# Attention of one encoder step: bias, scale and maximum in one operation, own banks for turned cache keys and pairs' results, four turned buffers

## The chip, the cores and the metric

The kernel runs on one core of a Trainium2 chip. Five engines, each with its own in-order queue, work side by side and wait for each other by semaphores: TensorE (PE in the profile; its weight loads are PEld), VectorE (DVE), ScalarE (ACT), GpSimd (POOL) and SyncE (SP), which here issues the transfers. The metric is the device time of one execution in microseconds.

## The reference

One layer of a streaming encoder, for 1024 prompt frames and for 8 streams of 16 new frames. A projection feeds two branches, attention and a gated delta rule; both are merged, projected, and followed by an MLP. The change lies in attention alone. It has 8 heads of 64 and a learned bias by clipped relative distance. Prompt queries in chunks of 64 see their own chunk and the 8 before it; the decode queries of a stream see its 512 cached keys and its own 16 new ones:

```
sc  = q @ k.T * 64 ** -0.5 + rel_bias[clip(distance, -128, 128)]   # -inf outside the band
p   = softmax(sc)
out = p @ v
```

Everything is in float32.

## The kernel before

The stages run one behind the other: input norm, input projection, attention (`stage_attention`, L538), delta rule, tail with merge and MLP. Each is a block of engine programs, and the next begins when all of them are done.

Attention works in units. A block b of 128 prompt queries has eight units, one per head, with n = min(b + 1, 5) tiles of 128 keys; behind them comes one decode unit, stream b, in which all 8 heads' 16 queries fill the 128 rows, with 4 tiles of cached keys and one of new keys. So there are 8 blocks of 9 units, 72 in all. A unit of a full block is 128 x 640 scores.

A unit goes through these steps, in a loop over steps `st` written out for each engine (L736, L835, L956):

- TensorE makes the scores of two heads at a time at an even head (`scores_pair`), one head in each of the two buffers `S[0]`, `S[1]`; the decode unit's scores (`scores_stream`) need the stream's cached keys turned.
- VectorE's `soft` (L768) adds the bias: the far columns, where the distance is clipped, by scale and one number per head (L779), the two near tiles by scale and a bias matrix (L782); in full blocks a small memset masks 64 rows of 64 columns (L790); then the negated maximum of the row (L811).
- ScalarE takes the exp with that maximum and sums the row (L745).
- VectorE's `recip` (L813) inverts the sum and scales the row, one step later.
- TensorE transposes the row, three steps later, into the one bank pair `TR` (`turn`, kind "P", L915); ScalarE copies it to one of two buffers `pt` (L734).
- TensorE multiplies with the values, four steps later, for two heads in a row (`values_pair`, L937) into `O[0]` and `O[1]`, or for the stream (L952); VectorE's `out` (L823) copies the result away five steps later.

`TR` is also used for two side works: the cached keys of a stream, eight transposes at a time, twice a block (kind "K", L925), and the turned result of a decode unit (kind "X", L919). All users of `TR` take turns in one written order (`jobs`, L613), and each waits for ScalarE's copy of the one before.

In a step VectorE does `soft`, then `recip` of the unit before, then `out`; TensorE does scores, prompt values, the turns, decode values; ScalarE does the copies out of `TR`, then exp. Before the loop values, keys and conv tails are transposed into token order and staged, and the bias matrix is made by a transfer and 32 small matmuls. SP then loads cached keys and values of the streams (two buffers each, 1 MB a load) and writes the new keys and values to their outputs (L659 to L667); the staged keys lie in the memory of the delta rule's result (`k_out`, L566). GpSimd does nothing in the loop.

Of the kernel before, what the change touches and what calls it, by code (L numbers as in the profile page):

```python
# [20 lines left out]
P = 128  # L21
# [516 lines left out]
def stage_attention(env):  # L538
# [14 lines left out]
    rb_in, ext_out, hank_in, sb_in, picked = sems(env, "a", "rb_in", "ext_out", "hank_in", "sb_in", "picked")  # L553
    ext_made, pre_made, pre_a, pre_d, bias_made, saved = sems(
        env, "a", "ext_made", "pre_made", "pre_read_act", "pre_read_dve", "bias_made", "saved")
    s_made, s_read, s_biased, s_max, p_made, p_scaled = sems(
        env, "a", "s_made", "s_read", "s_biased", "s_max", "p_made", "p_scaled")
    tr_made, tr_read, av_made, av_read, r_made, qd_made = sems(
        env, "a", "tr_made", "tr_read", "av_made", "av_read", "r_made", "qd_made")
    with ExitStack() as c:  # L560
# [8 lines left out]
        bias = sb("bias", [P, AH, 2 * P])  # L569
        bias_s = sb("bias_s", [P, P + TS])  # L570
        bias_own = sb("bias_own", [P, NB * (P + TS)])
        bias_own_b = bias_own[:, 0:NB * P].rearrange("p (b m) -> p b m", m=P)
        bias_own_d = bias_own[:, :].rearrange("p (b m) -> p b m", m=P + TS)[:, :, 0:TS]
        rb, ext = sb("rb", [AH, 2 * NR + 1]), sb("ext", [AH, 3 * P])
# [6 lines left out]
        s = [sb(f"s{i}", [P, KEYS]) for i in range(SR)]  # L581
        nmax, rsum, rinv = sb("nmax", [P, SR]), sb("rsum", [P, SR]), sb("rinv", [P, SR])
        pt = [sb(f"p_t{i}", [P, KEYS]) for i in range(2)]
        so = sb("stream_out", [P, P])
# [28 lines left out]
        def jobs(st):  # L613
            out = []
            if 0 <= st - 3 < NU:
                out.append(("P", st - 3))
            b, h = divmod(st, STEP)
            if b and h == AH - 3:
                out.append(("X", stream(b - 1)))
            if b < NB and h in (AH - 4, AH - 2):  # L620
                out.append(("K", 2 * b + (h == AH - 2)))
            return out

        STEPS = NU + 6
        order = [j for st in range(STEPS) for j in jobs(st)]
        job = {j: n for n, j in enumerate(order)}

        @block.sync
        def _(sp):
# [5 lines left out]
            def load_k(b):  # L635
                if b >= 2:
                    sp.wait_ge(tr_made, job["K", 2 * (b - 2) + 1] + 1)
                sp.dma_start(kc[b % 2][:, :, :], I["cache_attn_k"][0, b].rearrange("(t p) h d -> p t (h d)", p=P)
                             ).then_inc(k_landed[b % 2], 16)

            def load_v(b):
                if b >= 2:
                    sp.wait_ge(av_made, stream(b - 2) + 1)
                sp.dma_start(vc[b % 2][:, :, :], I["cache_attn_v"][0, b].rearrange("(t p) h d -> p t (h d)", p=P)
                             ).then_inc(v_landed[b % 2], 16)
# [9 lines left out]
            for h in range(AH):  # L655
                sp.dma_start(bias_s[h * TS:(h + 1) * TS, :], bias[0:TS, h, 0:P + TS]).then_inc(sb_in, 16)
# [18 lines left out]
        def _(pool):  # L675
# [17 lines left out]
            step(pool.memset(env.pick[:, 31:32], 1.0))  # L693

        def pre_read(eng, n, copy, sem):
# [8 lines left out]
            elif kind == "tail":  # L704
                dst, src = tail_out[:, t * 512:(t + 1) * 512], bank[0:ROWS, :]
            else:
                dst, src = bias[:, 2 * t:2 * t + 2, :].rearrange("p h m -> p (h m)"), bank
# [3 lines left out]
        def _(act):  # L711
# [3 lines left out]
            def tr_out(j):  # L715
                kind, x = j
                act.wait_ge(tr_made, job[j] + 1)
                if kind == "P":
                    n = keys_of(x)[2] * P if prompt(x) else KEYS
                    if x >= 2:  # L720
                        act.wait_ge(av_made, x - 1)
                    dst, src = pt[x % 2][:, 0:n], TR[:, 0:n]
                elif kind == "X":
                    b = x // STEP
                    turned = TR[:, 0:P].rearrange("p (j w q) -> p j w q", w=2, q=TS)
                    act.activation(env.oa[0:64, :, TP + TS * b:TP + TS * (b + 1)], turned[0:64, :, 0, :], ACT.Copy)
                    dst, src = env.oa[64:P, :, TP + TS * b:TP + TS * (b + 1)], turned[64:P, :, 1, :]
                else:
                    b, half = divmod(x, 2)
                    if b >= 2:  # L730
                        act.wait_ge(s_made, stream(b - 2) + 1)
                    dst = kt[b % 2][:, 2 * half:2 * half + 2, :].rearrange("p a b -> p (a b)")
                    src = TR[:, :]
                act.activation(dst, src, ACT.Copy).then_inc(tr_read, 1)  # L734

            for st in range(STEPS):  # L736
                for j in jobs(st):
                    tr_out(j)
                if st < NU:
                    n = keys_of(st)[2] * P if prompt(st) else KEYS  # L740
                    act.wait_ge(s_max, st + 1)
# [3 lines left out]
                    act.activation(x, x, ACT.Exp, bias=nmax[:, st % SR:st % SR + 1],  # L745
# [3 lines left out]
        def _(dve):  # L749
            dve.wait_ge(rb_in, 16)  # L750
            dve.tensor_copy(ext[:, 0:2 * P], rb[:, 1:2 * NR + 1]).then_inc(ext_made, 1)
            dve.tensor_copy(ext[:, 2 * P:3 * P], rb[:, 2 * NR:2 * NR + 1].to_broadcast([AH, P])
                            ).then_inc(ext_made, 1)
# [8 lines left out]
            dve.memset(bias[0:64, :, P + 64:2 * P], NEG).then_inc(bias_made, 1)  # L762
            dve.wait_ge(bias_made, 2)

            biased = 0
            n_qd = 2

            def soft(u):  # L768
                nonlocal biased
# [3 lines left out]
                if u >= SR:  # L773
                    dve.wait_ge(tr_made, job["P", u - SR] + 1)
                if prompt(u):
                    b, h, n, _ = keys_of(u)
                    W, near = n * P, min(n * P, 2 * P)
                    if W > near:
                        dve.tensor_scalar(x[:, 0:W - near], ps[:, 0:W - near], SC, bias[:, h, 0:1],  # L779
                                          ALU.mult, ALU.add).then_inc(s_biased, 1)  # L780
                        biased += 1
                    dve.scalar_tensor_tensor(out=x[:, W - near:W], in0=ps[:, W - near:W], scalar=SC,  # L782
                                             in1=bias[:, h, 2 * P - near:2 * P], op0=ALU.mult,
                                             op1=ALU.add).then_inc(s_read, 1)
                    dve.wait_ge(s_read, u + 1)
                    if W > near:
                        dve.wait_ge(s_biased, biased)
                    if n == 5:

                        dve.memset(x[64:P, 0:64], NEG).then_inc(s_biased, 1)  # L790
                        biased += 1
                        dve.wait_ge(s_biased, biased)
                else:
                    W, b = KEYS, u // STEP
                    if b == 0:
                        dve.wait_ge(sb_in, 16 * AH)
                        dve.tensor_copy(bias_own_d, bc(bias_s[:, P:P + TS], 1, NB)).then_inc(bias_made, 1)
                    dve.tensor_scalar(x[:, 0:3 * P], ps[:, 0:3 * P], SC, bias_s[:, 0:1],
                                      ALU.mult, ALU.add).then_inc(s_biased, 1)
                    dve.scalar_tensor_tensor(out=x[:, 3 * P:4 * P], in0=ps[:, 3 * P:4 * P], scalar=SC,  # L800
                                             in1=bias_s[:, 0:P], op0=ALU.mult, op1=ALU.add).then_inc(s_biased, 1)
                    if b == 0:
                        dve.wait_ge(bias_made, 3)
                    dve.scalar_tensor_tensor(out=x[:, 4 * P:5 * P], in0=ps[:, 4 * P:5 * P], scalar=SC,
                                             in1=bias_own_b[:, b, :], op0=ALU.mult, op1=ALU.add).then_inc(s_read, 1)
                    biased += 2
                    dve.wait_ge(s_read, u + 1)
                    dve.wait_ge(s_biased, biased)
                if u >= SR:
                    dve.wait_ge(p_made, u - SR + 1)  # L810
                dve.tensor_reduce(nmax[:, r:r + 1], x[:, 0:W], AX.X, ALU.max, negate=True).then_inc(s_max, 1)  # L811
# [11 lines left out]
            def out(u):  # L823
                if prompt(u):
                    b, h = divmod(u, STEP)
                    half = slice(AD * (h % 2), AD * (h % 2) + AD)
                    dve.wait_ge(av_made, u + 1)
                    dve.tensor_copy(env.oa[half, h // 2, b * P:(b + 1) * P], O[u % 2][half, 0:P]).then_inc(av_read, 1)
                else:
                    dve.wait_ge(av_made, u + 1)  # L830
                    if u >= STEP:
                        dve.wait_ge(tr_made, job["X", u - STEP] + 1)
                    dve.tensor_copy(so[:, :], O[u % 2][:, 0:P]).then_inc(av_read, 1)

            for st in range(STEPS):  # L835
                if st < NU:
                    soft(st)
                if st + 1 < NU and not prompt(st + 1):
# [13 lines left out]
                if 0 <= st - 5 < NU:  # L852
                    out(st - 5)

        @block.tensor
        def _(pe):
# [37 lines left out]
            def scores_stream(u):  # L894
                pe.wait_ge(s_read, u - 1)
                ps, b = S[u % 2], u // STEP
                pe.wait_ge(tr_read, job["K", 2 * b + 1] + 1)
# [9 lines left out]
            def turn(j):  # L907
                kind, x = j
                if job[j]:
                    pe.wait_ge(tr_read, job[j])  # L910
# [1573 lines left out]
```

## Time and profile before

| | |
|---|---|
| median of 3 runs (range) | 2150.34 us (2143.91 to 2155.2) |
| profiled execution, its own time | 2142.44 us |
| span of the profiled execution, first to last instruction | 2140.7 us |
| mean granted TensorE clock | 0.961 of full speed |
| busy: PE, PEld, DVE, ACT, POOL | 1980.2, 1780.6, 801.0, 656.4, 584.8 us |
| attention, from the profile's timeline | about 621 to 856 us |
| its loop | 636 to 856 us |

The profile gives for each instruction its start and duration, and for idle time of an engine the instruction of another engine that ended it. In a row of the timeline, `[0.76 <-DVE oa_ob L828]` says that the engine was idle for 0.76 us before and that this VectorE copy released it. The granted clock is 1.00 at 2.4 GHz and 0.50 at 1.2 GHz.

### The profile page before, as it was taken

What the parts mean: (1) busy time and instruction counts of PE and PEld (TensorE: products, weight loads), DVE (VectorE), ACT (ScalarE), POOL (GpSimd) and SP (SyncE); (2) the same over time, 40 slices, a digit from 0 to 9 for tenths busy, and PEclk for the clock granted to TensorE, in tenths of its full rate; (3) what the DMA queues carried; (4) which work ended last, traced back from release to release, by engine and by line L of the source; (5) the groups of instructions that cost most, each with busy time, mean ns of one, the idle gap of its engine ahead of it and who ended that gap; (6) DMA issues with size and microseconds to landing.
All of it is one profiled execution on the core that took longest, in us unless ns stands there. A gap on an engine that the chain in (4) does not pass through costs nothing. (4 is left out here: it accounts for less than half of the span.)

```text
span 2140.7 us, 34184 instructions
## 1 busy us (share of the span) xinstructions
PE 1980.2 (93%) x13954; PEld 1780.6 (83%) x13954; DVE 801.0 (37%) x1579; ACT 656.4 (31%) x1241; POOL 584.8 (27%) x455
## 2 busy tenths in 40 slices
PE   4999999999987777788869999999999999999998
PEld 3899999999984455677759987988889999999996
DVE  3111577111136886354545319122222222222225
ACT  5100222100024554344444325422222222222222
POOL 8021121112100000423325414422223333333233
PEclk7999999999997998799969999999999999999999
DMA  4122222622234220231014324211111111111114
GB/s 121 53 94 93 72 94 89 231 83 94 83 136 159 82 77 1 81 100 42 27 60 150 114 92 145 63 40 40 40 40 40 42 56 41 40 47 43 40 55 162
DMA packets 159272, 169.18 MB, mean 79 GB/s; under 512 B 14188, under 2 KB 130044, under 8 KB 159151
## 3 DMA queue, kind: packets, MB, share of 16 engines
q1 hardware_dynamic: 152814, 141.52, 21.7%
q10 hardware_dynamic: 6336, 25.96, 3.0%
q8 instruction: 87, 1.43, 0.3%
q14 instruction: 35, 0.28, 0.0%
HBM read 126.84 MB, written 40.55 MB: 78 GB/s over the span
## 5 line engine op out<-in xcount | busy, mean ns | idle before, releaser
L2252 DVE TENSOR_TENSOR t_acc<-t_acc,t_B 128x512 f32<-128x512 f32 x252 | 173.1, 687 | 541.0 <-PE t_B L2345 541.0
L116 PE MATMUL i_ps<-x_hi,i_w_lo 128*128 128x384 f32 x1056 | 354.0, 335 | 0.0
L116 PE MATMUL i_ps<-x_lo,i_w_hi 128*128 128x384 f32 x1056 | 353.8, 335 | 0.0
L116 PE MATMUL i_ps<-x_hi,i_w_hi 128*128 128x384 f32 x1056 | 353.8, 335 | 0.0
L2332 PE MATMUL t_B<-t_merged_hi,t_wm_lo 128*128 128x384 f32 x768 | 256.9, 335 | 1.0 <-POOL t_wm_lo L1957 1.0
L2332 PE MATMUL t_B<-t_merged_lo,t_wm_hi 128*128 128x384 f32 x768 | 256.6, 334 | 0.0
L2332 PE MATMUL t_B<-t_merged_hi,t_wm_hi 128*128 128x384 f32 x768 | 256.6, 334 | 0.0
L106 POOL TENSOR_TENSOR i_w_lo<-i_w_raw,i_w_hi 128x1024 fp32r<-128x1024 f32 x44 | 104.9, 2385 | 444.6 <-ACT i_w_hi L101 444.6
L1957 POOL TENSOR_TENSOR t_wm_lo<-t_raw,t_wm_hi 128x1024 fp32r<-128x1024 f32 x49 | 118.6, 2421 | 296.1 <-ACT t_wm_hi L2032 296.1
L116 PEld LDWEIGHTS i_ps<-x_hi,i_w_lo 128*128 128x128 f32 x1056 | 199.2, 189 | 0.0
L116 PEld LDWEIGHTS i_ps<-x_lo,i_w_hi 128*128 128x128 f32 x1056 | 199.1, 189 | 0.0
L116 PEld LDWEIGHTS i_ps<-x_hi,i_w_hi 128*128 128x128 f32 x1056 | 199.1, 188 | 0.0
L454 DVE COPY i_out<-i_ps 128x384 f32<-128x384 f32 x96 | 53.4, 557 | 336.7 <-PE i_ps L116 332.0
L1991 POOL TENSOR_TENSOR t_f_lo<-t_f,t_f_hi 128x384 fp32r<-128x384 f32 x96 | 97.2, 1013 | 212.5 <-ACT t_f_hi L2131 212.5
L101 ACT ACTIVATE i_w_hi<-i_w_raw 128x1024 fp32r<-128x1024 f32 x44 | 46.6, 1062 | 352.8 <-PE i_ps L116 352.7
L2032 ACT ACTIVATE t_wm_hi<-t_raw 128x1024 fp32r<-128x1024 f32 x49 | 51.4, 1052 | 316.5 <-PE t_B L2345 314.6
L2332 PEld LDWEIGHTS t_B<-t_merged_hi,t_wm_lo 128*128 128x128 f32 x768 | 144.2, 188 | 1.8 <-POOL t_wm_lo L1957 1.3
L2332 PEld LDWEIGHTS t_B<-t_merged_lo,t_wm_hi 128*128 128x128 f32 x768 | 144.2, 188 | 0.6
L2332 PEld LDWEIGHTS t_B<-t_merged_hi,t_wm_hi 128*128 128x128 f32 x768 | 144.2, 188 | 0.0
L2345 PE MATMUL t_B<-t_wm_hi,t_f_lo 128*128 128x512 f32 x306 | 121.2, 396 | 0.0
L2345 PE MATMUL t_B<-t_wm_hi,t_f_hi 128*128 128x512 f32 x306 | 120.1, 393 | 0.0
L2345 PE MATMUL t_B<-t_wm_lo,t_f_hi 128*128 128x512 f32 x306 | 120.0, 392 | 0.0
(318 smaller groups left out, 3497.8 us busy)
## 6 DMA issues: line engine op xcount, KB each, us to landing
proj<-i_out ACTq DMA_DIRECT2D x44, 576.0 KB, 2.8
i_w_raw<-in_w_in SPq DMA_DIRECT2D x44, 512.0 KB, 3.9
t_raw<-in_w_up SPq DMA_DIRECT2D x32, 512.0 KB, 4.3
t_raw<-in_w_down SPq DMA_DIRECT2D x32, 512.0 KB, 3.6
t_gates<-proj SPq DMA_DIRECT2D x48, 192.0 KB, 2.6
a_k_cache<-in_cache_attn_k SPq DMA_DIRECT2D x8, 1024.0 KB, 5.6
a_v_cache<-in_cache_attn_v SPq DMA_DIRECT2D x8, 1024.0 KB, 5.3
d_c<-proj SPq DMA_DIRECT2D x3, 1536.0 KB, 7.1
```

What stands on the lines that cost most here:

```text
L101: act.activation(w.hi[s][:, :, :], w.raw[s][:, :, :], ACT.Copy).then_inc(w.hi_made, 1)
L106: pool.tensor_tensor(w.lo[s][:, :, :], w.raw[s][:, :, :], w.hi[s][:, :, :].bitcast(F32), ALU.subtract).then_inc(w.lo_made, 1)
L116: last = pe.matmul(out, a[s][:, c, :], b[:, c, tokens], start=k == 0, stop=k == n - 1)
L454: dve.tensor_copy(st[s][:, g * TG:(g + 1) * TG], ps[3 * s + g][:, 0:TG]).then_inc(free, 1)
L1957: pool.tensor_tensor(flat(lo), flat(raw[n % 2]), flat(h).bitcast(F32), ALU.subtract).then_inc(lo_made, 1)
L1991: pool.tensor_tensor(f_lo[j % 2][a][:, group(g)], f[e % 2][:, :], f_hi[j % 2][a][:, group(g)].bitcast(F32), ALU.subtract).then_inc(f_lo_ma ...
L2032: act.activation(flat(made_in(key)[0]), flat(raw[n % 2]), ACT.Copy).then_inc(hi_made, 1)
L2252: dve.tensor_tensor(a, a, B[(ND * j + d) % 4][:, :], ALU.add).then_inc(added, 1)
L2332: last = pe.matmul(B[5 + e % 3][:, 0:TG], p_[:, cc, :], q_[:, cc, group(g)], start=n == 0, stop=n == 3 * DC - 1)
L2345: done = pe.matmul(B[(ND * min(i, NP_ - 2) + d) % 4][:, :], p_[:, tile(t)], q_[:, cols], start=first and n == 0, stop=last and n == 5)
```

## The change

- Bias, scale and maximum become one VectorE operation: `tensor_tensor_reduce` writes -(scores + bias) / 8 and the minimum of it (the negated maximum), with the bias divided by the scale beforehand. The bias matrix is widened to all 640 columns: GpSimd fills the far columns and the 64 x 64 mask once. The decode unit takes two such operations, the second starting from the first one's minimum; its mask of the other streams' keys is a window that slides over one small buffer. ScalarE's exp gets a scale of -1.
- `soft` of both heads of a pair is done at the even head.
- `TR` is used by the probabilities alone. Cached keys are turned four transposes at a time, four times a block, in a bank `TK` of their own, which the turned decode results share.
- There is one bank `O` in place of two. Both heads of a pair go to its two halves of rows; one copy of 128 rows takes the pair away.
- There are four buffers `pt` in place of two; the third and fourth, and two of the five score buffers, lie in memory that is not yet in use, the third and fourth `pt` on the staged keys, so that ScalarE waits once for the output transfers (`saved`).
- Values come one step later (st - 5) and ahead of the turns, the copies of results one step later (st - 6).

```diff
-        O = [c.enter_context(nc.psum_tensor(f"a_O{i}", [P, 512], F32)) for i in range(2)]
+        TK, O = (c.enter_context(nc.psum_tensor(f"a_{name}", [P, 512], F32)) for name in ("TK", "O"))
...
+        def group(u):
+            return 5 * (u // STEP) + u % STEP // 2
+        def side_jobs(st):
+            b, h = divmod(st, STEP)
             out = []
+            if b and h == AH - 2:
+                out.append(("X", b - 1))
+            if b < NB and AH - 5 <= h < AH - 1:
+                out.append(("K", 4 * b + h - AH + 5))
             return out
...
+            step(pool.tensor_copy(bias[:, :, 0:FAR], bc(bias[:, :, FAR], 2, FAR)))
+            pool.memset(bias[64:P, :, 0:64], NEG).then_inc(far_made, 1)
+            pool.wait_ge(far_made, 1)
+            pool.wait_ge(sb_in, 16 * AH)
+            pool.tensor_copy(bias_s[:, 0:FAR], bc(bias_s[:, FAR], 1, FAR)).then_inc(far_made, 1)
...
+            def turned(u):
+                n = keys_of(u)[2] * P if prompt(u) else KEYS
+                act.wait_ge(tr_made, u + 1)
+                if u == 2:
+                    act.wait_ge(saved, 16 * 6)
+                if u >= 4:
+                    act.wait_ge(av_made, group(u - 4) + 1)
+                act.activation(pt[u % 4][:, 0:n], TR[:, 0:n], ACT.Copy).then_inc(tr_read, 1)
...
             for st in range(STEPS):
-                for j in jobs(st):
-                    tr_out(j)
+                if 0 <= st - 3 < NU:
+                    turned(st - 3)
+                for j in side_jobs(st):
+                    side_out(j)
                 if st < NU:
...
-                    act.activation(x, x, ACT.Exp, bias=nmax[:, st % SR:st % SR + 1],
+                    act.activation(x, x, ACT.Exp, scale=-1.0, bias=nmax[:, st % SR:st % SR + 1],
...
                     b, h, n, _ = keys_of(u)
-                    W, near = n * P, min(n * P, 2 * P)
...
+                    W = n * P
+                    if n > 2:
+                        dve.wait_ge(far_made, 1)
+                    dve.tensor_tensor_reduce(x[:, 0:W], ps[:, 0:W], bias[:, h, KEYS - W:], -SC, -NEG, ALU.add, ALU.min,
+                                             least).then_inc(s_read, 1)
...
+                dve.wait_ge(av_made, group(u) + 1)
                 if prompt(u):
                     b, h = divmod(u, STEP)
+                    dve.tensor_copy(env.oa[:, h // 2, b * P:(b + 1) * P], O[:, 0:P]).then_inc(av_read, 1)
...
             for st in range(STEPS):
-                if st < NU:
+                if st < NU and (st % STEP % 2 == 0 or not prompt(st)):
                     soft(st)
+                    if prompt(st):
+                        soft(st + 1)
...
                     recip(u)
-                if 0 <= st - 5 < NU:
-                    out(st - 5)
+                u = st - 6
+                if 0 <= u < NU and (u % STEP % 2 or not prompt(u)):
+                    out(u)
...
             def values_pair(u):
-                pe.wait_ge(tr_read, job["P", u + 1] + 1)
+                pe.wait_ge(tr_read, u + 2)
                 if u:
-                    pe.wait_ge(av_read, u)
+                    pe.wait_ge(av_read, group(u))
...
-                u = st - 4
-                if 0 <= u < NU and prompt(u) and u % STEP % 2:
-                    values_pair(u - 1)
-                for j in jobs(st):
-                    turn(j)
-                if 0 <= u < NU and not prompt(u):
-                    values_stream(u)
+                u = st - 5
+                if 0 <= u < NU:
+                    if not prompt(u):
+                        values_stream(u)
+                    elif u % STEP % 2:
+                        values_pair(u - 1)
+                if 0 <= st - 3 < NU:
+                    turn(st - 3)
+                for j in side_jobs(st):
+                    side_turn(j)
```

## Rows read from the trace of the kernel before

**Rows 1.** Busy times by block (start:end, length, busy per engine, clock, DMA share, GB/s).

```profile
652.00:674.98 22.98, 17.78 (x132) 9.94 (x132) 14.95 (x50) 10.98 (x31) 0.00 (x0) 0.70 0.64 219
674.98:697.56 22.58, 16.08 (x156) 9.47 (x156) 18.53 (x58) 12.62 (x31) 0.00 (x0) 1.00 0.29 100
697.56:722.64 25.08, 18.54 (x180) 11.23 (x181) 21.19 (x58) 14.45 (x31) 0.00 (x0) 1.00 0.27 89
...
751.44:780.53 29.09, 21.95 (x231) 15.29 (x232) 24.72 (x65) 16.53 (x31) 0.00 (x0) 1.00 0.22 73
...
838.95:855.97 17.02, 11.00 (x101) 8.24 (x101) 4.91 (x14) 4.17 (x8) 0.00 (x0) 0.62 0.00 1
```

**Rows 2.** Groups by line and form in the full blocks, VectorE.

```profile
L811 DVE TENSOR_REDUCE a_nmax<-a_s 128x1 f32<-128x640 f32 x36 | 29.5, 820 | 1.5 <-DVE a_s L790 0.3
L779 DVE TENSOR_SCALAR a_s<-a_S,a_bias 128x384 f32<-128x384 f32 x32 | 19.6, 612 | 9.6 <-PE a_S L889 9.2
L821 DVE TENSOR_SCALAR a_s<-a_s,a_rinv 128x640 f32<-128x640 f32 x35 | 19.4, 553 | 1.2
L782 DVE SCALAR_TENSOR_TENSOR a_s<-a_S,a_bias 128x256 f32<-128x256 f32 x32 | 13.2, 412 | 0.0
```

**Rows 3.** The same groups, ScalarE.

```profile
L745 ACT ACTIVATE a_s<-a_s,a_nmax 128x640 f32<-128x640 f32 x36 | 29.7, 825 | 6.3 <-DVE a_nmax L811 6.2
L734 ACT ACTIVATE a_p_t<-a_TR 128x640 f32<-128x640 f32 x33 | 23.2, 703 | 30.6 <-PE a_TR L915 30.2
...
L745 ACT ACTIVATION_READ_ACCUMULATOR a_s<-a_s,a_nmax 128x1 f32 x36 | 6.8, 188 | 0.0
L734 ACT ACTIVATE a_p_t<-a_TR 128x512 f32<-128x512 f32 x3 | 1.8, 597 | 2.6 <-PE a_TR L915 2.6
...
L726 ACT ACTIVATE oa_ob<-a_TR 64x64 f32<-64x64 f32 x4 | 0.9, 217 | 1.7 <-PE a_TR L919 1.7
```

**Rows 4.** Timeline of a full block, VectorE and TensorE (start, length, instruction).

```profile
788.31 0.15 DVE L818 RECIPROCAL a_rinv<-a_rsum 128x1 f32<-128x1 f32 x1
789.08 0.29 DVE L828 COPY oa_ob<-a_O 64x128 f32<-64x128 f32 x1
...
787.41 1.35 PE L889 MATMUL a_S<-k,q 64*128 64x512 f32 x8 [0.32 <-DVE a_s L782]
789.52 1.31 PE L937 MATMUL a_O<-a_p_t,a_v_tok 128*64 128x128 f32 x20 [0.76 <-DVE oa_ob L828]
790.77 0.77 PE L915 MATMUL a_TR<-ident,a_s 128*128 128x128 f32 x5
792.33 0.77 PE L915 MATMUL a_TR<-ident,a_s 128*128 128x128 f32 x5 [0.79 <-ACT a_p_t L734]
793.03 1.08 PE L952 MATMUL a_O<-a_v_cache,a_p_t 128*32 128x128 f32 x32
...
794.25 1.35 PE L889 MATMUL a_S<-k,q 64*128 64x512 f32 x8
```

**Rows 5.** Timeline of block 0 (ScalarE, SP) and the DMA share of two microseconds.

```profile
644.47 0.28 ACT L734 ACTIVATE a_p_t<-a_TR 128x128 f32<-128x128 f32 x1 [0.18 <-PE a_TR L915]
...
649.89 0.58 SPq L659 DMA_DIRECT2D out_prompt_k<-a_k_out  x1
...
654.62 1.05 SPq L666 DMA_DIRECT2D out_sample_conv<-a_tail_out  x1
...
658.00:660.00 2.00, 1.95 (x9) 1.25 (x9) 1.90 (x7) 0.00 (x0) 0.00 (x0) 0.50 0.76 201
```

**Rows 6.** Timeline of TensorE behind two gaps, and the clock behind the second.

```profile
841.95 1.31 PE L937 MATMUL a_O<-a_p_t,a_v_tok 128*64 128x128 f32 x20 [2.36 <-DVE oa_ob L828]
843.19 1.33 PE L915 MATMUL a_TR<-ident,a_s 128*128 128x128 f32 x5
...
1063.71 0.55 PE L1614 MATMUL d_B<-ident,d_c 128*64 128x128 f32 x6 [1.87 <-DVE d_kq L1454]
...
1064.00:1065.00 1.00, 1.00 (x24) 1.00 (x22) 0.31 (x1) 0.15 (x1) 1.00 (x2) 1.00 0.06 16
```

More of the change, by code:

```diff
@@ L610, in keys_of @@
             return b, h, n, (b - n + 1) * P
-        def jobs(st):
+        def group(u):
+            return 5 * (u // STEP) + u % STEP // 2
+        def side_jobs(st):
+            b, h = divmod(st, STEP)
             out = []
[L615 to L621, printed above, removed]
-            return out
-        STEPS = NU + 6
-        order = [j for st in range(STEPS) for j in jobs(st)]
-        job = {j: n for n, j in enumerate(order)}
+            if b and h == AH - 2:
+                out.append(("X", b - 1))
+            if b < NB and AH - 5 <= h < AH - 1:
+                out.append(("K", 4 * b + h - AH + 5))
+            return out
+        STEPS = NU + 7
+        side = {j: n for n, j in enumerate(j for st in range(STEPS) for j in side_jobs(st))}
         @block.sync
@@ L706, in pre_read @@
             else:
-                dst, src = bias[:, 2 * t:2 * t + 2, :].rearrange("p h m -> p (h m)"), bank
+                dst, src = bias[:, 2 * t:2 * t + 2, FAR:], bank.rearrange("p (h m) -> p h m", h=2)
             copy(dst, src).then_inc(sem, 1)
@@ L760, in _ @@
             dve.wait_ge(pre_d, NPRE // 2)
-            dve.memset(bias[0:64, :, P + 64:2 * P], NEG).then_inc(bias_made, 1)
+            dve.memset(bias[0:64, :, KEYS - 64:], NEG).then_inc(bias_made, 1)
             dve.wait_ge(bias_made, 2)
-            biased = 0
             n_qd = 2
             def soft(u):
-                nonlocal biased
                 r = u % SR
@@ L773, in soft @@
                 if u >= SR:
-                    dve.wait_ge(tr_made, job["P", u - SR] + 1)
+                    dve.wait_ge(tr_made, u - SR + 1)
+                    dve.wait_ge(p_made, u - SR + 1)
+                least = nmax[:, r:r + 1]
                 if prompt(u):
                     b, h, n, _ = keys_of(u)
-                    W, near = n * P, min(n * P, 2 * P)
[L778 to L792, printed above, removed]
+                    W = n * P
@@ L798, in soft @@
[L798 to L801, printed above, removed]
+                        dve.tensor_copy(bias_own[:, P - TS:P], bias_s[:, REACH:]).then_inc(bias_made, 1)
+                        dve.wait_ge(far_made, 2)
@@ L802, in soft @@
+                    dve.tensor_tensor_reduce(x[:, 0:REACH], ps[:, 0:REACH], bias_s[:, 0:REACH], -SC, -NEG, ALU.add, ALU.min,
+                                             part[:, 0:1]).then_inc(s_part, 1)
+                    dve.wait_ge(s_part, b + 1)
                     if b == 0:
                         dve.wait_ge(bias_made, 3)
-                    dve.scalar_tensor_tensor(out=x[:, 4 * P:5 * P], in0=ps[:, 4 * P:5 * P], scalar=SC,
-                                             in1=bias_own_b[:, b, :], op0=ALU.mult, op1=ALU.add).then_inc(s_read, 1)
@@ L806, in soft @@
[L806 to L811, printed above, removed]
+                    dve.tensor_tensor_reduce(x[:, REACH:KEYS], ps[:, REACH:KEYS], bias_own[:, P - TS - TS * b:2 * P - TS - TS * b], -SC, part[:, 0:1],
+                                             ALU.add, ALU.min, least).then_inc(s_read, 1)
@@ new lines, in side_turn @@
+            def side_turn(j):
+                kind, x = j
+                if side[j]:
+                    pe.wait_ge(tk_read, side[j])
+                if kind == "X":
+                    pe.wait_ge(av_read, group(stream(x)) + 1)
+                    last = pe.transpose(TK[:, 0:P], so[:, :], env.ident[:, :])
+                else:
+                    b, pair = divmod(x, 4)
+                    pe.wait_ge(k_landed[b % 2], 16 * (b // 2 + 1))
+                    for t in range(4):
+                        last = pe.transpose(TK[:, t * P:(t + 1) * P], kc[b % 2][:, t, pair * P:(pair + 1) * P],
+                                            env.ident[:, :])
+                last.then_inc(tk_made, 1)
```

127 lines of the change are left out of this document (56 added, 71 removed).

## The prediction

> **What bounds the kernel now.** I read first the page's slices and chain of waits: the chain names lines of the tail only, and the timeline shows the stage behind attention starting on all engines together, right behind attention's last copy; so what this stage loses or gains arrives at the end in full. Then I cut its loop by the decode units' softmax into the query blocks, one row each [rows 1]. From the fifth block on every block takes 29.1 us at full TensorE clock, with VectorE busy for 24.72, TensorE for 21.95, ScalarE for 16.53. The reader should see that VectorE comes nearest to a bound (85%), but is not one: 4.4 us of each block it waits. The groups by line [rows 2] say what fills it: per head the biased copy (0.612 + 0.412), the maximum (0.820), the scaling of the probabilities (0.553). The timeline of one pair of heads [rows 4] says what it waits for: TensorE's scores, and TensorE in turn waits 0.76 us for a VectorE copy out of O. So two in-order engines wait for each other, and what a change does must be read from the order of their instructions, not from busy time.
>
> **The change, part by part.**
>
> *Fused operation.* It takes the biased copy, the patch of 64 columns and the maximum (three or four instructions) and puts one in their place; the trace has no such instruction. Bounds for 640 columns: below, 0.553, the cheapest pass over this width [rows 2]; above, 1.84, the old passes one behind the other (0.612 + 0.412 + 0.820). The maximum alone reads 640 columns in 0.820; the biased copy takes more only because it starts twice. The nearest row is thus the maximum's, and I add 0.08 for writing out the minimum, half of what ScalarE's read-out of its sum takes (0.188 [rows 3]): 0.90, and 1.75 for two with the issue overlapped. VectorE's busy time per block falls to about 9 x (0.90 + 0.77) + 2.3 for the copies = 17.3. By busy time alone this change would be a clear gain.
> The Trainium skill (VectorE: DVE Perf Modes, Two Vector instructions with no wait between them) says that an operation that also writes out its accumulator is two instructions. No run here shows that on VectorE; by it each head would have two rows, and by ScalarE's price for the second the pair would take 1.9 instead of 1.75, about 2 us more over the four full blocks' chains.
>
> *Pairs, one O.* This is where I expect the time to go. VectorE now does, at an even head: the softmax step of both heads of the pair, then the scaling of the head before, and only then the copy of a finished pair out of O. All results go through one O, and TensorE's next values product waits for that copy. At heads 0 and 2 of a block, and for the previous block's decode unit at head 4, the copy that TensorE needs is queued behind two fused operations, and these wait for scores that TensorE has only just made. TensorE, standing at the values product, has nothing else: transposes and the next scores are queued behind it, and ScalarE's exps wait behind the copies of those transposes. So two steps of the loop become one chain, with the durations of [rows 4]:
> scores 1.35 + 0.05 to start + two fused 1.75 + reciprocal to copy 0.77 (788.31 to 789.08) + copy to values 0.44 (789.08 to 789.52) = 4.36; values to transposes 1.25 (789.52 to 790.77); transposes to the next scores 0.70 (as 792.33 to 793.03): 6.31.
> Heads 0 and 1: 6.31. Heads 2 and 3: 6.31 + 0.55 for a quarter of the cache keys' transposes (four, where five take 0.77) = 6.86. Heads 4 to 8, by what ends last each time: scores to copy to decode values 4.36; values 1.22 (793.03 to 794.25); transposes 0.80; turned copy 0.75; quarter of turned keys on ScalarE 0.65 (0.597 for this width [rows 3]); exp 0.87; scaling, copy out of O, to values 1.21: 9.86. Then values 1.25, transposes 0.80, copy 0.75, the decode result's two small copies 0.45 (2 x 0.217), the last keys' quarter 0.62 on TensorE and 0.65 on ScalarE, exp 0.87, scaling and copy 1.21, values 1.25, transposes 0.70: 8.55. Sum 6.31 + 6.86 + 18.4 = 31.6 a block, against 29.1.
> Own banks for the turned keys take nothing off this chain: TensorE waits for O there, not for the transposes' bank. The four turned buffers take away ScalarE's wait for the values product, which ends almost none of its idle time now: 30.2 of 30.6 us before these copies end with the transposes [rows 3].
>
> *Clock.* The chain leaves TensorE idle for 3.0 us at head 4 and some 2.3 at heads 0 and 2, where now it idles 0.8. In this trace a gap of 2.36 in a busy stretch was followed by half clock (transposes 1.33 instead of 0.77), and one of 1.87 was not [rows 6]. At half clock transposes, keys and scores behind the gap stretch by about 1.7: +1 behind head 4, +1.8 and +2.3 behind heads 0 and 2, so between 0 and 5 a block. I take 2.5, since 3.0 lies above the gap that cost the clock and 2.3 just below it: 34.1 a block, +5.0, four times: +20.
> The Trainium skill has it so (TensorE: Matmul & The Clock Gate, What's actually happening): throttled is the default state and activity releases it. The gap of 2.36 agrees with it, the one of 1.87 shows that not every pause costs the clock; if all three gaps of a block did, the end would come 10 us later than I forecast, and if none did, 10 earlier.
>
> *Narrower blocks.* Blocks 1 to 3 (22.98, 22.58, 25.08 [rows 1]) have 256 to 512 columns, so every term of the chain shrinks and the excess with it: 0, +1.5, +3.5 (block 1 runs at clock 0.70 already). Bounds: -3 and +6 for each.
>
> *Third turned buffer.* It lies on the staged keys, so ScalarE's third copy out of the transposes' bank first waits until the six result transfers have landed. Now that copy starts at 644.47 [rows 5]. The transfers are issued by SP from 649.89 to 655.7, behind the loads and eight small bias transfers, and the DMA engines are still 0.76 busy at 658 to 660: landed between 657.5 and 660. Queued behind the wait are ScalarE's exps, thus VectorE's scaling, and TensorE's transposes; scores and softmax steps run only to head 7. What is left of block 0 then takes about 6 us, so its decode softmax ends near 664.5, where it now starts at 652.0 and ends at about 653.9: +11, between +8 and +14, the one term that is paid once.
>
> *Bias work.* GpSimd's copies of the far columns (3072 elements a partition) lie in block 0, where everybody waits for the transfers and the first user is block 2; the second, for the decode unit, comes after a transfer that has landed by then. Cost 0; without that cover some 4 us once, at the pace of VectorE's maximum (640 in 0.820 [rows 2]). Scaling the bias rows by 8 and the smaller memset: 0, hidden by the first transposes. ScalarE's exp with a scale of -1: the same instruction. SP's loads wait for other semaphores, with two buffers and 25 us in hand: 0.
>
> *Drain.* After the last scores the tail takes 17.0 us [rows 1] at clock 0.62, mostly transposes and copies in turn; the values go by the same single O, the steps are one more, the maximum is gone: -1, between -4 and +2.
>
> **Sum.** 11 + 0 + 1.5 + 3.5 + 20 - 1 = +35 on the profiled execution's 2142.4 (span 2140.7 and 1.7 around it): 2177. The median of the runs before is 7.9 above the profiled one; I add it: 2185, rounded to 2184.
>
> **Rivals.**
> *Faster.* With VectorE at 17.3 a block, TensorE would be the bound if the copy out of O were never late: blocks at 22, so 4 x 7.1 = 28, some 3 each in blocks 2 and 3, less the 11 of block 0: 2127 by the runs' median; 2116 if the transfers land early. For it: busy times, and that keys and decode results no longer hold up the transposes' bank. Against it: it decides at the values product of heads 1 and 3; only a fused pair so short that the chain of 6.31 falls below 4.9 (22 over 4.5 pairs of steps) would do, and even at 0.553 apiece the chain is 5.6 and the block about 29.
> *No gain, no loss.* Fused operation at its lower end (chain shorter by 0.65 three times a block, gaps of 1.7 that keep the clock), transfers early: 2152.
> *Fused operation does not fuse.* At 1.84 apiece each of three chains a block is 1.9 longer: 5.6 x 4 and some 8 in the narrower blocks: 2214.
> *Cold clock throughout.* If TensorE never regains full clock, the chain is about 9 instead of 6.3 and a block about 42: +13 x 4, +10 earlier, +11: 2223. Against it: from values product to the next scores it works without a break; for it: in the tail now, with gaps of 0.8 between transposes, it stays low.
>
> **Chances.** Forecast 0.60 (2162 to 2208); cold clock 0.09; not fused 0.08; no change 0.08; faster 0.15. The range 2138 to 2226 leaves out most of the faster case and the worst of the cold one. A difference of 0.5%, about 10 us, is what can be told from none: slower 0.77, same 0.08, faster 0.15.
>
> **What would show it.** Right: TensorE's values product waiting 2 to 3 us for the copy out of O twice or three times a block; VectorE waiting for scores at every even head; blocks of 31 to 36; clock below 1.0 in them; ScalarE's third turned copy near 659. A fused row of about 0.82 with or without a short second one. Wrong: blocks under 29, or TensorE's waits on O below 1 us, or the third copy before 650.

## The result, and the profile after

The changed kernel takes 2166.98 us (median of 8 runs, 2160.84 to 2172.69), the kernel before 2145.74 (8 runs, 2139.16 to 2155.2): a ratio of 1.0092 with an interval of 1.0069 to 1.0116, so slower. Forecast were 2184 and slower. The profiled execution of after took 2170.07 us (span 2168.3, mean granted clock 0.951), 27.6 more than that of before.

The loop, cut at the decode softmax as in [rows 1] (start:end, length, busy us of PE, PEld, DVE, ACT and POOL, clock, DMA share, GB/s; the first row is block 0 from 636 on, the last the drain):

```profile
636.00:664.10 28.10, 10.11 (x59) 5.70 (x57) 6.36 (x36) 7.30 (x26) 3.43 (x3) 0.57 0.76 244
664.10:686.98 22.88, 17.16 (x129) 10.63 (x125) 9.69 (x46) 10.79 (x33) 0.00 (x0) 0.70 0.22 77
686.98:710.09 23.11, 16.80 (x151) 9.90 (x151) 11.30 (x46) 12.02 (x33) 0.00 (x0) 0.93 0.27 93
710.09:736.77 26.68, 19.22 (x175) 11.84 (x175) 12.81 (x46) 13.50 (x34) 0.00 (x0) 0.94 0.24 79
736.77:768.48 31.71, 23.37 (x215) 16.86 (x215) 14.30 (x46) 15.40 (x34) 0.00 (x0) 0.89 0.20 69
768.48:799.75 31.27, 22.73 (x230) 16.70 (x230) 14.38 (x46) 15.76 (x34) 0.00 (x0) 0.95 0.20 69
799.75:834.04 34.29, 25.75 (x230) 18.57 (x230) 14.38 (x46) 15.87 (x34) 0.00 (x0) 0.85 0.16 55
834.04:868.27 34.23, 25.69 (x230) 18.62 (x230) 14.39 (x47) 15.87 (x34) 0.00 (x0) 0.85 0.00 1
868.27:881.33 13.06, 8.39 (x121) 6.58 (x121) 3.47 (x13) 4.56 (x10) 0.01 (x1) 1.00 0.00 1
```

Against before, block 0 ends 12.1 us later (664.10, was 652.00 [rows 1]); blocks 1 to 3 change by -0.1, +0.5 and +1.6; the four blocks from the fifth on by +2.9, +2.2, +5.0 and +5.2; the drain by -4.0. Together +25.4. VectorE's busy time fell from 24.72 to 14.4 a block while the blocks grew: the relief is real (e4 shows what it is worth by itself), but here something else sets the length. The last three full blocks hold the same instructions, yet come in two lengths, 31.3 at clock 0.95 and 34.3 at 0.85.

The VectorE groups that answer to [rows 2], here over the whole loop (640 to 880), so that the counts are higher in part:

```profile
L801 DVE CUSTOM_DVE_ANT_0 a_s<-a_S,a_bias 128x640 f32<-128x640 f32 x32 | 25.1, 822 | 39.6 <-PE a_S L894 39.6
L825 DVE TENSOR_SCALAR a_s<-a_s,a_rinv 128x640 f32<-128x640 f32 x40 | 22.1, 553 | 1.4
...
L801 DVE DVE_READ_ACCUMULATOR2_ANT a_nmax<- 128x1 f32 x60 | 5.0, 83 | 0.0
```

One fused operation costs what the maximum alone cost (820), and VectorE waits for scores ahead of it. The waits of TensorE and VectorE in blocks 1 to 7 (664.10 to 868.27; us in total, times, longest; L943 and L957 are the values products of a pair and of a decode unit; "issue" on L957 is also O, for the copy had just ended):

```profile
DVE a_s L801 <- PE a_S L894: 56.0, 26, 4.8
...
PE a_O L943 <- DVE oa_ob L831: 25.9, 19, 2.0
...
PE a_O L957 <- issue: 16.0, 7, 2.6
```

The timeline shows the ring of which these are parts:

```profile
836.21 1.35 PE L894 MATMUL a_S<-k,q 64*128 64x512 f32 x8
...
837.59 0.82 DVE L801 CUSTOM_DVE_ANT_0 a_s<-a_S,a_bias 128x640 f32<-128x640 f32 x1 [1.80 <-PE a_S L894]
...
838.34 0.82 DVE L801 CUSTOM_DVE_ANT_0 a_s<-a_S,a_bias 128x640 f32<-128x640 f32 x1
...
839.75 0.28 DVE L831 COPY oa_ob<-a_O 128x128 f32<-128x128 f32 x1
...
840.18 1.31 PE L943 MATMUL a_O<-a_p_t,a_v_tok 128*64 128x128 f32 x20 [1.92 <-DVE oa_ob L831]
841.43 1.33 PE L917 MATMUL a_TR<-ident,a_s 128*128 128x128 f32 x5
842.69 2.40 PE L894 MATMUL a_S<-k,q 64*128 64x512 f32 x8
...
845.12 0.82 DVE L801 CUSTOM_DVE_ANT_0 a_s<-a_S,a_bias 128x640 f32<-128x640 f32 x1 [4.43 <-PE a_S L894]
...
847.71 1.91 PE L943 MATMUL a_O<-a_p_t,a_v_tok 128*64 128x128 f32 x20 [1.92 <-DVE oa_ob L831]
```

Read it from the first row down: scores, two fused operations, a copy, values, transposes, the next scores: 836.21 to 842.69, 6.48 us. Behind the gap of 1.92 transposes take 1.33 and scores 2.40, where 0.77 and 1.35 is the full clock. So 6.48 holds 0.56 of half clock: from transposes to scores it is 1.26, not 0.70. In the block from 768.48 on, the ring behind the same gap keeps the full clock and takes 5.91 (770.65 to 776.56), where 6.31 was forecast:

```profile
770.65 1.35 PE L894 MATMUL a_S<-k,q 64*128 64x512 f32 x8
...
774.62 1.31 PE L943 MATMUL a_O<-a_p_t,a_v_tok 128*64 128x128 f32 x20 [1.92 <-DVE oa_ob L831]
775.86 0.77 PE L917 MATMUL a_TR<-ident,a_s 128*128 128x128 f32 x5
776.56 1.35 PE L894 MATMUL a_S<-k,q 64*128 64x512 f32 x8
```

Block 0, at the answers to [rows 5]:

```profile
653.97 1.05 SPq L676 DMA_DIRECT2D out_sample_conv<-a_tail_out  x1
...
658.92 0.28 ACT L739 ACTIVATE a_p_t<-a_TR 128x128 f32<-128x128 f32 x1 [16.81 <-DMA out_sample_conv<-a_tail_out]
659.26 0.47 PE L917 MATMUL a_TR<-ident,a_s 128*128 128x128 f32 x1 [15.00 <-ACT a_p_t L739]
```

ScalarE's third turned copy waits 16.81 us for the last result store, and TensorE's transposes behind it 15.00.

### The profile page after: what moved, and what is told of

Same layout as the page of the kernel before. It is cut to its first block and busy times, and to the rows that moved or that the text cites. A ratio compares the mean times of both kernels' runs of the same rounds, so it can differ in the third digit from the quotient of the medians.

```text
span 2168.3 us, 34069 instructions
## 1 busy us (share of the span) xinstructions
PE 1991.6 (92%) x13954; PEld 1793.6 (83%) x13954; DVE 732.7 (34%) x1467; ACT 651.8 (30%) x1257; POOL 589.0 (27%) x458
```

## Experiments

Medians are compared with the 2166.98 of the changed kernel or with one another; ratios are to the kernel before, timed beside each. Its medians beside the runs went from 2144.98 to 2147.98, so a difference of 3 us between two kernels' medians says nothing. Theory: the copy out of the one result bank, queued behind two fused operations, closes a ring; its gaps cost the clock; the third buffer's wait costs block 0. Rivals: the pairing itself, the clock alone, the scores. One part of the ring was not tried by itself: TensorE has the values ahead of the transposes, one step later than before, and no run puts them back.

**e1, the copy first in VectorE's step.**

```diff
             for st in range(STEPS):
+                u = st - 6
+                if 0 <= u < NU and (u % STEP % 2 or not prompt(u)):
+                    out(u)
...
-                u = st - 6
-                if 0 <= u < NU and (u % STEP % 2 or not prompt(u)):
-                    out(u)
```

> The changed kernel with one move on VectorE: the copy of the pairs' result out of its one bank stands at the head of a step, ahead of the two fused operations, not at its end. Theory (the copy queued behind the next pair's fused operations holds the values product): the waits of the values products for the copy of 1.9, 1.9 and 2.6 us in a full block go, the clock stays at 1.0 in the full blocks, and these last 23.5 to 27 us instead of 31.3 to 34.3; with 1 to 3 us from each narrower block the whole is 25 to 40 us below the changed kernel, 2127 to 2142 us, that is a ratio of 0.991 to 0.998 to the kernel before. Rival (the price is the pairing itself: the two fused operations stand in the ring of scores, whatever the copy does): full blocks stay at 30 to 34 us and the time within 8 us of the changed kernel's 2167.

Measured 2099.38 us, ratio 0.9798 (0.9774 to 0.9821): 67.6 less by moving three lines, well beyond the 25 to 40. A narrow and a full block, and a pair in the full one:

```profile
665.00:680.00 15.00, 12.84 (x129) 7.58 (x129) 9.69 (x46) 10.60 (x33) 0.00 (x0) 0.97 0.32 111
...
759.57:782.00 22.43, 20.87 (x234) 15.18 (x232) 14.57 (x47) 15.77 (x34) 0.00 (x0) 1.00 0.23 87
```

```profile
765.23 1.35 PE L894 MATMUL a_S<-k,q 64*128 64x512 f32 x8
...
765.61 0.28 DVE L831 COPY oa_ob<-a_O 128x128 f32<-128x128 f32 x1
...
766.61 0.82 DVE L801 CUSTOM_DVE_ANT_0 a_s<-a_S,a_bias 128x640 f32<-128x640 f32 x1 [0.72 <-PE a_S L894]
767.20 1.31 PE L943 MATMUL a_O<-a_p_t,a_v_tok 128*64 128x128 f32 x20
```

The copy runs beside the scores and the values no longer wait. TensorE is now the bound, 20.87 of 22.43. The size was missed in the narrow blocks: I took 1 to 3 us from each, they gave 7.9, 6.3 and 7.9 (22.88 to 15.00, and so on). Their ring had cost as much all along; against before it had only been hidden by what the rest of the change saves: e1's blocks 1 to 3 are 8.0, 5.8 and 6.3 shorter than those before, of which the fused operation by itself gives 1.0, 2.0 and 2.2 (e4).

**e2, the third buffer without the wait.**

```diff
-                if u == 2:
+                if u == 10:
                     act.wait_ge(saved, 16 * 6)
...
+            return pt0[u % 2] if u in (2, 3, 6, 7) else pt[u % 4]
```

> The changed kernel with the turned probabilities of heads 2, 3, 6 and 7 of block 0 (128 keys each) in memory of their own, so that the wait for the six result stores stands at the second head of block 1 and no longer at the third head of block 0. Theory: the third copy of turned probabilities goes from 658.9 to 641 to 646 us and the decode softmax of block 0 starts at 650 to 655 instead of 664.1; later blocks as in the changed kernel: 9 to 13 us less, 2154 to 2158 us, ratio to the kernel before 1.004 to 1.0065. Rival (the decode softmax of block 0 is held by its own bias columns, by the turned keys or by the transfers that fill the queues until 659 anyway): it starts after 660 and the time stays above 2163.

Measured 2155.46 us, 1.0047 (1.0026 to 1.0069): 11.5 less. The third copy starts at 643.36, the decode softmax at

```profile
650.14 0.69 DVE L815 CUSTOM_DVE_ANT_0 a_s<-a_S,a_bias_s 128x512 f32<-128x512 f32 x1 [0.40 <-POOL a_bias_s L716]
```

and waits for GpSimd's fill of its own bias columns. As expected.

**e3, both.**

> Both edits of the two runs before in one kernel: the result's copy first in a step, and the third buffer without the wait. Theory (two separate causes that add up): 34 to 53 us below the changed kernel, 2114 to 2133 us, a ratio of 0.985 to 0.994 to the kernel before. Rival (one cause hides the other, or the stores' traffic slows blocks 1 and 2 once they run earlier): no more than the better of the two runs alone gives.

Measured 2093.85 us, 0.9757 (0.9736 to 0.9779). Behind e1 the wait's removal brings 5.5 by the medians, not 11.5. Block 0's softmax comes 13.9 earlier (651.14 against 665.00), but block 1 then takes 18.2 us instead of 15.0:

```profile
651.14:669.37 18.23, 15.45 (x124) 9.13 (x126) 9.79 (x46) 10.59 (x32) 0.00 (x0) 0.73 0.79 262
```

TensorE is busy for 15.45 of it at clock 0.73, in e1 for 12.84 at 0.97: 2.6 of the 3.2 us are the lower clock, whose cause no run separates. At the end of the loop 10.6 are left (last decode softmax at 793.78, in e1 at 804.42), so in attention the causes nearly add. Of the profiled executions, though, e3's is the longer one (2099.29, the slowest of its five; e1's took 2097.52): behind that softmax it spends 12.4 us more, at clock 0.87 and 0.81 between 860 and 1060 (e1: 0.93 and 0.88). What attention gains does not reach the end in full in every execution.

**e4, the fused operation alone**, put into the kernel before (its loop, banks and buffers kept).

```diff
-                        dve.tensor_scalar(x[:, 0:W - near], ps[:, 0:W - near], SC, bias[:, h, 0:1],
-                                          ALU.mult, ALU.add).then_inc(s_biased, 1)
...
-                dve.tensor_reduce(nmax[:, r:r + 1], x[:, 0:W], AX.X, ALU.max, negate=True).then_inc(s_max, 1)
...
+                    dve.tensor_tensor_reduce(x[:, 0:W], ps[:, 0:W], bias[:, h, KEYS - W:], -SC, -NEG, ALU.add, ALU.min,
+                                             least).then_inc(s_read, 1)
```

> The kernel before with the fused operation alone (widened bias, made as in the changed kernel): scores softened head by head, two banks for results, two turned buffers, the cache keys turned in the common bank, all as before. Theory (the fused operation takes VectorE off the bound, and what the changed kernel loses comes with its other parts): VectorE 15 to 16 us busy in a full block instead of 24.7, full blocks 23.5 to 26 us instead of 29.1, 18 to 30 us below the kernel before, a ratio of 0.986 to 0.992. Rival (the ring of scores, exponential, scaling and turning sets the pace, not VectorE's busy time): full blocks 27.5 to 29 us, ratio 0.996 to 1.002.

Measured 2120.6 us, 0.9893 (0.9867 to 0.9918):

```profile
768.36:794.41 26.05, 21.55 (x231) 15.11 (x231) 15.88 (x49) 16.20 (x32) 0.00 (x0) 1.00 0.17 60
```

This part gains by itself, 3.0 us a full block, as the theory had it; together with the others, in the order that they have in the changed kernel, it became a loss.

**e5, the gaps filled.**

```diff
+            def fill(st):
...
+                for _ in range(10):
+                    pe.transpose(TK[:, 384:512], env.ident[:, :], env.ident[:, :])
...
+                if u % STEP in (4, 6):
+                    fill(u + 6)
                 if u:
                     pe.wait_ge(av_read, group(u))
...
             def values_stream(u):
                 pe.wait_ge(tr_read, u + 1)
+                fill(u + 5)
```

> The changed kernel, its chain as it is, with ten transposes of the identity (into spare columns of the bank of the turned cache keys, read by nobody) ahead of each of the three values products of a block that wait for the copy; at 0.15 us each (five transposes took 0.77 us at full clock) they take 1.5 us of the 1.9 to 2.6 us that TensorE stood idle there. Theory (the idle itself follows from the copy's place, and about 3 us of each full block on top of it are work at the lower of the clock's two levels, called forth by those gaps): granted clock 0.97 to 1.0 in the full blocks, these 30 to 31.5 us instead of 31.3 to 34.3, 6 to 14 us less in all, 2153 to 2161 us, ratio to the kernel before 1.0035 to 1.0075. Rival (the chain alone sets the length and the clock costs nothing that is not hidden in it): the time stays within 3 us of 2167, or grows by as much as 10 us where the added transposes make the values late.

Measured 2146.5 us, 1.0004 (0.9989 to 1.0019): 20.5 less by adding work, more than expected.

```profile
787.83:817.27 29.44, 24.57 (x260) 18.47 (x260) 14.37 (x46) 15.75 (x34) 0.00 (x0) 1.00 0.20 68
```

```profile
789.99 1.35 PE L894 MATMUL a_S<-k,q 64*128 64x512 f32 x8
...
795.81 1.35 PE L894 MATMUL a_S<-k,q 64*128 64x512 f32 x8
...
802.06 1.35 PE L894 MATMUL a_S<-k,q 64*128 64x512 f32 x8
```

Clock 1.00, full blocks 28.6 to 29.4; block 1, which ran at 0.70 in both kernels, 18.78 at 0.97. The two rings of a block, from scores to scores, take 5.82 and 6.25 (789.99 to 802.06), the second with a quarter of the keys' transposes in it. So of e1's 67.6 about 20 are the clock that the gaps cost, and the rest, by subtraction, the idle itself (29.44 against 22.43).

**e6, one fused operation per step.**

```diff
-                if st < NU and (st % STEP % 2 == 0 or not prompt(st)):
+                if st < NU:
                     soft(st)
-                    if prompt(st):
-                        soft(st + 1)
```

> The changed kernel with one fused operation per step, as the kernel before had it, instead of two in the even steps; one result bank and the copy at the end of a step stay. Theory (the copy stands behind whatever VectorE has to do in its step; with one fused operation less ahead of it the values start 0.75 us sooner, three times in a block): full blocks 1.5 to 4 us shorter, 12 to 26 us less in all, 2141 to 2155 us, ratio to the kernel before 0.998 to 1.0045. Rival one (pairing is the whole of the loss, the copy's place none): about what the move of the copy gave, 2100 to 2110 us. Rival two (the wait for the scores is what holds the copy, not the operations behind it): within 5 us of 2167.

Measured 2136.13 us, 0.9963 (0.9944 to 0.9982): 30.9 less, between the theory's 26 and rival one.

```profile
809.20:836.63 27.43, 21.14 (x230) 15.28 (x230) 14.36 (x46) 15.75 (x34) 0.00 (x0) 1.00 0.01 1
```

A pair's values still wait for the copy, at most 1.2 us, those of the decode unit 1.8, and the last two blocks hold the clock at 1.00. Shorter gaps saved their own length (27.43 against e5's 29.44, both at full clock) and most of the clock's price with it.

**e7, two result banks**, cache keys back in the bank of turned probabilities.

```diff
-        TK, O = (c.enter_context(nc.psum_tensor(f"a_{name}", [P, 512], F32)) for name in ("TK", "O"))
+        TK = TR[:, 0:512]
+        O = [c.enter_context(nc.psum_tensor(f"a_O{i}", [P, 512], F32)) for i in range(2)]
...
+                if group(u) >= 2:
+                    pe.wait_ge(av_read, group(u) - 1)
```

> The changed kernel with two banks for results, used in turn, so that a values product waits for the copy of the pair before the last; the cache keys and the decode result are turned in the first bank of the turned probabilities instead, in order with these. The copy stays at the end of a step and the two fused operations stay together. Theory (one bank together with the copy's late place makes the chain; with a second bank the late place costs nothing): no waits of the values for the copy, full blocks 23.5 to 26.5 us (22.4 of the copy first, and 0.3 to 1 us for each of the four turnings of cache keys in the common bank), 2100 to 2125 us, ratio 0.979 to 0.991. Rival (TensorE's next scores and not the result bank are late): full blocks 29 to 33 us, ratio above 1.0.

Measured 2144.43 us, 1.0001 (0.9977 to 1.0025), 19 above the range that I expected. No values product waits for the copy any more, so the result bank did hold them, against the rival. But the run changes two things at once, and the common bank's price was set too low:

```profile
795.72:827.26 31.54, 26.17 (x232) 17.56 (x233) 14.47 (x46) 16.69 (x35) 0.00 (x0) 0.84 0.17 57
827.26:854.34 27.08, 21.71 (x232) 15.05 (x232) 14.47 (x46) 16.15 (x32) 0.00 (x0) 1.00 0.01 2
```

```profile
805.46 0.70 ACT L740 ACTIVATE a_p_t<-a_TR 128x640 f32<-128x640 f32 x1 [0.43 <-PE a_TR L921]
806.26 0.63 PE L937 MATMUL a_TR<-ident,a_k_cache 128*128 128x128 f32 x4 [0.84 <-issue]
```

Each turning of keys waits 0.84 for ScalarE's copy of the probabilities. At full clock the block takes 27.08 against e1's 22.43: some 1.2 for each of the four turnings, if all of it is theirs, where 0.3 to 1 was taken. One of the last three blocks loses the clock as well (0.84). So the keys' own bank seems worth having once the ring is open; no run gives up that bank alone.

**e8, the stores earlier**: e3 with the two loads for the next stage behind the stores in SyncE's queue.

> The kernel with both edits, and in SyncE's queue the two loads for the next stage (1.5 MB each, 4.5 to 5 us of issue) behind the bias columns and the six result stores, instead of ahead of them. Theory (block 0's decode softmax waits only for its bias columns, which landed near 650, and block 1 lost 3.2 us to the stores' end): the decode softmax of block 0 at 645 to 648 instead of 651.1, block 1 15 to 16.5 us instead of 18.2, 4 to 8 us less than 2093.9: 2086 to 2090 us, ratio 0.972 to 0.9745. Rival (the loads for the next stage then come late for it, or traffic is the bound there): no gain, 2092 to 2100 us.

Measured 2088.16 us, 0.9730 (0.9701 to 0.9760), the fastest, though its interval overlaps e3's. The total is as expected, its place is not: block 0's softmax starts at 648.74, where it now waits for scores, and block 1 still takes 17.7, at clock 0.76, so the stores' end was not what it had lost. Loads that come 11 us later are not missed (0.75 MB each by the trace, not the 1.5 that I wrote).

**e9, e1 with one fused operation per step** (the edit of e6).

> The kernel with the copy first (e1), with one fused operation per step instead of two in the even steps. Theory (with the copy out of the chain a full block is bound by TensorE, 22.4 us long for some 22 us of work, and pairing the softening is worth next to nothing): full blocks 22.3 to 23.5 us, within 8 us of the 2099.4 of the copy first, ratio 0.977 to 0.983. Rival (pairing lets the next scores start earlier and is what brought the blocks to 22.4): full blocks 24.5 to 27 us, 2110 to 2130 us, ratio 0.984 to 0.993.

Measured 2106.2 us, 0.9815 (0.9786 to 0.9844): the full blocks stay at 22.43, block 1 takes 18.7 at clock 0.72 instead of 15.0 at 0.97. With the copy first, pairing is worth little: the interval overlaps e1's.

**e10, e4 with the copy first** (the edit of e1).

> The kernel before with the fused operation alone (e4), and the copy of results first in a step as in e1. Theory (with two result banks and one fused operation per step no values product waited for the copy in that kernel, so its place is worth nothing there; the loss in the changed kernel comes from late copy and single bank together): within 5 us of 2120.6, ratio 0.987 to 0.9915. Rival (the copy's place costs time in any order of the other parts): 8 to 25 us less, ratio 0.978 to 0.9855.

Measured 2131.31 us, 0.9929 (0.9903 to 0.9955): 10.7 slower, neither theory nor rival. There the values of a pair are issued in the very step in which VectorE copies the first of its heads:

```profile
774.43 0.28 DVE L824 COPY oa_ob<-a_O 64x128 f32<-64x128 f32 x1 [2.33 <-PE a_O L933]
```

VectorE stands at the copy for 2.0 to 2.3 us with the fused operation behind it; the full block takes 27.72 instead of 26.05. First is right only where the copy is already due.

**e11, e1 with two turned buffers.**

```diff
-                if u == 2:
-                    act.wait_ge(saved, 16 * 6)
-                if u >= 4:
-                    act.wait_ge(av_made, group(u - 4) + 1)
+                if u >= 2:
+                    act.wait_ge(av_made, group(u - 2) + 1)
```

> The kernel with the copy first (e1), with two buffers of turned probabilities instead of four, both in memory of their own, so that nothing waits for the result stores any more, but the copy of head u waits for the values product of the pair before. Theory (the two further buffers are needed once pairs run at TensorE's pace: the copy for the next pair waits for the values of the last, and TensorE's transposes behind it): 3 to 6 us more in a full block, 25.5 to 28.5 us, in all 2110 to 2132 us in spite of the 5 to 10 us that the missing wait for the stores gives back, ratio 0.984 to 0.994. Rival (two buffers suffice, since each pair's values come before the second transposes of the next): 2088 to 2097 us, ratio 0.973 to 0.9775.

Measured 2123.28 us, 0.9895 (0.9870 to 0.9921), as the theory had it; full blocks take 26.5 to 28.0. Between 740 and 815 ScalarE's copies wait for the values products (us in total, times, longest):

```profile
ACT a_p_t L736 <- PE a_O L940: 23.6, 11, 2.8
```

With the ring open the two further buffers are worth 24 us and more, for e11 is spared the wait for the stores (block 0 ends at 650.37, in e1 at 665.00). Inside the ring no run takes them away.

## Why the prediction was right, step by step

- *Fused operation:* 0.90 for one and 1.75 for two was too dear. One is 0.822 and the short read of its accumulator 0.083, but that read and the second operation start 0.75 behind the first (837.59, 838.34), so two take 1.57 from start to end. The 0.08 added for the read was its length by luck; it costs nothing in the chain. Nor does the biased copy take more than the maximum only because it starts twice: of its 0.20 a second start is about 0.15, estimated from 0.280 for 128 columns (L800 before) and 0.412 for 256 [rows 2]. The Trainium skill's two instructions (VectorE: DVE Perf Modes, Two Vector instructions with no wait between them) are there as two rows. The 1.9 worked out beside it with ScalarE's price did not come.
- *Pairs, one O:* right in kind. The ring is where it was put, e1 opens it, e6 shows the pair as a part of it, and e7 the single bank, though with the common bank's price on top. Its length was put too high: at full clock 5.91 for heads 0 and 1 (5.82 in e5), not 6.31. That the ring shown above takes 6.48 is luck: half clock hides the error. The gap at heads 0 and 2 is 1.92, not 2.3, at head 4 2.6, not 3.0.
- *Clock:* right in kind; 2.5 a block was taken, e5 shows 1.8 to 4.9 in the four full blocks and 1.6 to 4.1 in blocks 1 to 3. The ground for 2.5, how a gap's length compares with 2.36 and 1.87 [rows 6], did not hold: the gaps of 1.92 left the clock at full in the block from 768.48 on, and the same gaps were followed by half clock in the two blocks behind it. The length of one gap alone does not decide. The Trainium skill has activity release the throttle (TensorE: Matmul & The Clock Gate, What's actually happening). That agrees with e5: added work ran faster than none.
- *Full blocks together:* +20 taken, +15.2 measured. At full clock the block is 29.4 (e5), not 31.6: the two rings are 1.1 shorter together (12.07, not 13.17), the part of heads 4 to 8, written as 18.4 with every wait in line, 1.0. The clock errs the other way, some 3.7 a block on average for 2.5, so by luck the total came nearer than its terms.
- *Narrower blocks:* 0, +1.5, +3.5 taken; -0.1, +0.5, +1.6 measured.
- *Third buffer:* 11 taken, 12.1 measured on the trace, 11.5 by e2.
- *Drain:* -1 taken, -4.0 measured: it now ran at clock 1.00, before at 0.62 [rows 1].
- *Medians:* 7.9 was added because the profiled execution lay so far under the median of three runs; with eight it lies 3.3 under, and after's own lies 3.1 above its median. Against that 3.1 the 7.9 (less 1 lost in rounding) make 10 of the 17 us by which the forecast was too high; the other 7 are the sum, +35 for +25.4 in attention and 2.3 behind it.
- *Rivals:* of the faster one the blocks at 22 were right (22.43), but its 2127 was 28 above e1, half of it in the narrow blocks, which give 20 instead of 6. That only a shorter fused pair could bring it was wrong, for the copy's place does. That the keys' own bank and the four buffers take next to nothing off the chain was not tried inside the ring; outside it the buffers count (e11), and e7 suggests that the bank does.

## What to carry to other kernels

Follow a single bank's free-up through the order of the engine that empties it: if work that stands ahead of the copy waits for something that the other engine makes only behind the freed bank, the two close a ring, and busy times don't show it. Put such a copy where it is already due and before what waits (e1), not earlier (e10). Price a part of a change with the others' bound taken away: two buffers that the prediction set at almost nothing inside the ring were worth over 20 us outside it (e11).

## What was not expected of the hardware

- Ten useless transposes ahead of a wait, three times a block, made the kernel 20.5 us faster, and the granted clock of the full blocks rose with them (0.85 to 0.95 before, 1.00 after).
- The same instructions settle in two lengths, 31.3 and 34.3 us a block (clock 0.95 and 0.85), or in e7 27.1 and 31.5 (1.00 and 0.84), block by block within one execution. What chooses between them was not tried.
- VectorE's fused operation runs 640 columns in 0.822, as the maximum alone did, and its accumulator is read in 0.083, where ScalarE's takes 0.188 [rows 3].
